# 44 instead of 19 transposes of the identity on TensorE ahead of the first projection

### Which function is being tuned?

```python
def reference(x, ...):                       # x: (1, 2048, 1024) float32
    cos, sin = rope_tables(S, x.dtype)
    h = rms_norm(x, norm_mix_pre)
    z = h @ w_in                             # 1024 -> q 512 | k 128 | v 128 | u 512 | v' 512
    q, k = apply_rope(q, cos, sin), apply_rope(k, cos, sin)
    a_out = window_sink_attention(q, k, v, attn_sinks)       # chunks of 64, window 128
    g_in = gelu(z[..., o3:])
    s_out = spatial_gating(g_in u, g_in v', ...)             # blocks of 128, 4 groups
    mix = concat([rms_norm(a_out), rms_norm(s_out)]) @ w_out
    x = x + rms_norm(mix)
    f = swiglu(rms_norm(x), w_gate, w_up, w_down)            # 1024 -> 2816 -> 1024
    return x + rms_norm(f)
```

### What does the change do?

The loop ahead of the first projection writes 44 transposes in place of 19. Each is 128x128, reads the identity as both operands and writes the same 128 columns of bank T7. Nothing waits for them but TensorE's own next instruction.

```diff
@@ -985,7 +985,7 @@
             e.wait_ge(pool_consts, 3)
-            for _ in range(19):
+            for _ in range(44):
                 e.transpose(T7[:, 0:P], ident[:, :], ident[:, :])
 
             for k in range(KD):
```

### What does the profiler show before the change?

One profiled execution on the slowest core, in us unless ns is written; L12 is line 12 of the kernel. 1 busy time (PEld: TensorE's weight loads), 2 busy tenths in 40 slices (PEclk: granted clock), 3 DMA queues, 4 the chain that ended last, 5 costly groups with the idle time before them and its releaser, 6 DMA issues.

```text
span 283.2 us, 3529 instructions; the slowest of 8 cores (281.7 to 283.2 us)
## 1 busy us (share of the span) xinstructions
PE 269.3 (95%) x1370; PEld 223.6 (79%) x1370; DVE 166.7 (59%) x223; ACT 142.7 (50%) x235; POOL 22.3 (8%) x44
## 2 busy tenths in 40 slices
PE   5699989999999999999999999999999999999992
PEld 5698858877887888888888888888888888888881
DVE  0762798888888856455654664556545299520222
ACT  2856755894675694355344543554445196410100
POOL 1000360113311120000000000000000000000101
PEclk9599999999999999999999999999999999999998
DMA  6999999952363564845836648457475965600011
GB/s 116 332 317 325 308 327 315 338 172 74 98 201 130 167 182 161 249 113 190 238 133 223 156 175 260 95 208 219 153 223 171 275 193 181 218 1 0 2 74 74
DMA packets 16576, 52.30 MB, mean 185 GB/s; under 512 B 2352, under 2 KB 3504, under 8 KB 16560
## 3 DMA queue, kind: packets, MB, share of 16 engines
q1 hardware_dynamic: 16416, 52.07, 59.5%
q10 hardware_dynamic: 144, 0.01, 0.1%
HBM read 51.02 MB, written 1.05 MB: 184 GB/s over the span
## 4 chain that ended last, share of the span: by engine, by line
PE 76%; DMA 6%; ACT 4%; DVE 4%; SPq 4%; POOL 3%; issue 1%; DVEq 0%; POOLq 0%; ACTq 0%
PE S L798 11%; PE S L796 11%; PE S L797 11%; PE V L796 8%; PE V L798 8%; PE V L797 8%; DMA w_raw<-weights 6%; PE Z L798 5%; PE Z L796 5%; PE Z L797 5%; POOL qrot L283 2%; SPq L216 1%; ACT probs L376 1%; DVE ropeB L562 1%; PE KH L972 1%
## 5 line engine op out<-in xcount | busy, mean ns | idle before, releaser
L549 DVE TENSOR_TENSOR w_lo<-w_raw,w_hi 128x1024 fp32r<-128x1024 f32 x78 | 93.2, 1235 | 23.4 <-ACT w_hi L346 23.4
L346 ACT ACTIVATE w_hi<-w_raw 128x1024 fp32r<-128x1024 f32 x78 | 78.3, 1053 | 10.7 <-DMA w_raw<-weights 10.7
L796 PE MATMUL V<-w_hi,h2T_hi 128*128 128x512 f32 x96 | 38.2, 398 | 0.7 <-DVE h2T_lo L680 0.7
L798 PE MATMUL V<-w_hi,h2T_lo 128*128 128x512 f32 x96 | 37.5, 391 | 0.0
L797 PE MATMUL V<-w_lo,h2T_hi 128*128 128x512 f32 x96 | 37.4, 389 | 0.0
L796 PE MATMUL S<-w_hi,h2T_hi 128*128 128x512 f32 x80 | 31.6, 395 | 0.0
L798 PE MATMUL S<-w_hi,h2T_lo 128*128 128x512 f32 x80 | 31.2, 390 | 0.0
L797 PE MATMUL S<-w_lo,h2T_hi 128*128 128x512 f32 x80 | 31.2, 390 | 0.0
L796 PEld LDWEIGHTS V<-w_hi,h2T_hi 128*128 128x128 f32 x96 | 18.0, 188 | 4.9 <-issue 1.1
L798 PEld LDWEIGHTS V<-w_hi,h2T_lo 128*128 128x128 f32 x96 | 18.0, 188 | 3.9
L437 ACT ACTIVATE sil<-V,rstdy 128x256 f32<-128x256 f32 x12 | 5.7, 476 | 30.4 <-PE V L798 30.4
(11 more groups left out here) (191 smaller groups left out, 472.5 us busy)
## 6 DMA issues: line engine op xcount, KB each, us to landing
w_raw<-weights SPq DMA_DIRECT2D x86, 512.0 KB, 6.0
xT<-xt SPq DMA_DIRECT2D x8, 160.0 KB, 7.5
w_raw<-weights SPq DMA_DIRECT2D x4, 256.0 KB, 7.5
xtok<-x_tok SPq DMA_DIRECT2D x2, 512.0 KB, 13.3
out<-y SPq DMA_DIRECT2D x4, 256.0 KB, 2.1
xtok_halo<-x_tok SPq DMA_DIRECT2D x1, 512.0 KB, 15.3
postm<-post_mix SPq DMA_DIRECT2D x1, 512.0 KB, 10.5
postf<-post_ffn SPq DMA_DIRECT2D x1, 512.0 KB, 13.0
```

Of the source, the lines that this page charges most:

```text
L346: ins = e.activation(w_hi[s][:, :], w_raw[s][:, :], ACT.Copy)
L549: e.tensor_tensor(w_lo[s][:, :], w_raw[s][:, :], w_hi[s][:, :].bitcast(F32), ALU.subtract).then_inc(w_split, 1)
L796: e.matmul(out_ap, lhi, rhi, start=start, stop=False)
L798: return e.matmul(out_ap, llo, rhi, start=False, stop=stop)
```

### How fast was the old version?

| what | before |
|---|---|
| time, median of 3 | 285.11 us |
| the profiled execution | 285.36 us, span 283.2 us on core 7, the slowest |
| PE busy | 269.3 us, 95% of the span |
| DVE, ACT, POOL busy | 59%, 50%, 8% |
| granted TensorE clock, mean of core 7 | 0.985 |
| spans of cores 0 to 7 | 282.9, 282.4, 282.1, 282.0, 282.2, 282.8, 281.7, 283.2 us |
| core 1: first Q matmul; first transposes of q; idle before these | 17.43 us; 37.03 us; 0.83 us |
| core 3: the same | 20.17 us; 36.89 us; none |
| core 6: the same | 17.13 us; 36.67 us; 0.84 us |

### What did the forecast say?

The wait for rotated q, set by loads, was taken to bound the start: TensorE arrives at 19.3 + 16.9 = 36.2 us, before 38.16, then every core takes 245.0 to 245.4 us. Forecast 285.1 us, between 284.3 and 286.0.

### What happened to the run time?

The kernel now needs 5.8% more time.

The changed kernel took 301.36 us (median of four executions, 300.77 to 302.05), against 285.05 us of the kernel before: a ratio of 1.058, with an interval of 1.055 to 1.062. In all four executions every core had a mean granted clock of 0.892 to 0.899. Ratios in this text leave out executions in which the clock fell on some of the cores, but where it fell on all of them in every execution, nothing is left out.

A forecast was written before the change was run, and what follows sets the result against it.

The forecast's parts named there:

- the last of the sum: TensorE needs 16.9 us from Q stage start to the wait for rotated q, then 245.0 to 245.4 us to the end.
- The way to a slower kernel that the prediction named: Transposes don't hold the clock: KV stage takes 11.2 us from 10.6, transposes of q start at 38.7 us, giving 285.7 us.
- the 4.08 us that TensorE stood idle ahead of the KV stage are filled: On core 7, the added transposes fill the idle stretch from 5.46 us; TensorE gains 1.4 us there.
- nothing of this reaches the end: Core 7's 1.4 us gain becomes a longer wait ahead of the transposes of q; other cores' losses come out of theirs.
- the Q stage was forecast for 19.3 us: Core 7: 44 transposes at 0.207 us end at 10.6 us, then 8.6 us of KV stage, ending at 19.3 instead of 20.74.
- a loss of about 2 us on cores 1 and 6: Cores 1 and 6, whose Q stage began at 17.43 and 17.13 us, lose about 2 us there, absorbed by later waits.

### Why was the prediction wrong?

The prediction was 285.1 us, no change, and the measurement 301.4.

The step that failed is the last of the sum: that TensorE needs a fixed time from the start of the Q stage, and 245.0 to 245.4 us from the transposes of q to the end (245.5 on core 2). It took the clock as 1.0 once the KV stage was over, as it was in the one profiled execution of the kernel before, and did not weigh that it could be lower behind the change or in another execution (one of the kernel's three had taken 305.43 us). In the profiled execution the granted clock went to 0.81 in the midst of the KV stage, 15.0 us into the span of core 7, and stayed there to about 176 us; the other seven cores did the same within a microsecond or two, and their mean clocks, 0.892 to 0.899, are those of all four executions. A 512-column matmul took 0.2625 us in place of 0.228. From the transposes of q to the end core 7 then needed 298.6 - 37.47 = 261.1 us.

**The main cause of the measured 301.4 us is this fall of the clock to 0.81, for some 161 us, on every core.** It costs 20.8 us behind the start of the Q stage, against 5.1 us that the earlier start and the absorbed waits give back on core 7: 15.7, where the spans differ by 15.4.

The way to a slower kernel that the prediction named, the transposes not holding the clock, was the wrong way round: they brought it up. The KV stage ran at a pitch (from one start to the next) of 0.12 us, full clock, from its start at 9.10 us on core 7, and it was then, with all eight cores in that stage at 2.4 GHz, that the clock fell. The Trainium skill, TensorE: Matmul & The Clock Gate, Part 1, tells of a peak-current limiter that takes a die to 13/16 of its clock once a third core of it runs dense matmuls; the 0.81 of the rows agrees with that figure. The Trainium skill's advice, there too, to budget 13/16 for sustained dense matmuls on all cores would have made the kernel before slow as well, and the eight cores of its profiled execution ran at 0.985 to 0.997.

What held: on core 7 the 4.08 us that TensorE stood idle ahead of the KV stage are filled, the Q stage starts at 18.14 us in place of 20.74, and where the clock stays up, nothing of this reaches the end. One term was mis-sized on the way: the Q stage was forecast for 19.3 us, and for a loss of about 2 us on cores 1 and 6, but the transposes quicken within their row, 44 in 7.82 us and not in 9.1, so that core 1 lost 0.7 us and core 6 gained 0.4. Repeated on two other occasions, the same 44 transposes took 286.0 and 286.2 us, at the upper end of the forecast range and just beyond it, ratios 1.0006 (0.998 to 1.003) and 1.0011 (0.998 to 1.004). In the traced execution of the first of these, what TensorE gains on the slowest core is spent waiting ahead of the transposes of q, 1.24 and 0.38 us for split weights and 0.81 us for the rotated q, and from there to the end it was 245.1 us.

Is the change behind the fall? The counts point that way, without showing it. Cores that end near 299 us, as in the measurement, came up in none of 63 executions of the kernel before and of 20 with 30 transposes, and in 3 of 23 with 44. But in 2 of those 63 cores ran at 0.81 to 0.82 for nearly their whole span, so that the kernel with 19 transposes can fall early as well, and against these 3 of 23 is not a clear difference. How the cores enter the KV stage does change how often the early fall comes: when the 44 were followed by a wait until half of x was split, it came in 7 of 10, on the same chip on which plain 44 had it in 1 of 11, and 44 with three more transposes of the identity behind each step of the KV stage in none of 10. That dense real work of all cores at full clock is what does it, and that the longer warm-up leads there, is a guess that fits some of this. It is not shown: in the one traced execution of the held start, which did not fall, four cores went through part of the KV stage at half clock. Full clock at entry alone is not enough: with 30 transposes all eight cores had it in the execution traced, and the kernel took 285.6 us, with no fall in ten executions. Unbroken work of TensorE is not needed: the held start had breaks of 1.4 to 3.2 us in the execution traced, and fell in most of the others.

What stays open: why it fell on all eight cores in four of four executions at first, and on two or four cores in 3 of 23 later. The traces ahead of 15 us hardly differ: seven cores went through the KV stage without a stall in the first measurement, six in a traced repeat that did not fall. That the chip of the first measurement falls more easily is a guess; which one it was is not on record, and no run is known to have compared 19, 30 and 44 on it. That the falls at 299 us are like the traced one rests on their span and mean clock, and in one of the three later ones the mean clock was 0.917, not 0.89 to 0.90. By itself, a measured ratio of 1.058 is not the price of 25 transposes.

### What carries over to other kernels?

Ahead of any sum by durations, ask at which clock these were taken and what the sum becomes at another: here a fall to 0.81 cost 20.8 us, and the warm-up could remove a wait of 4.08 us at most. Before a few per cent on eight cores are put down to the program, look at the mean granted clock of all cores (0.895 against 0.99 here), and run the same program again elsewhere. A stage that waits further down for something that TensorE doesn't make gives back nothing when TensorE gets there sooner.

### What did the runs show of the hardware that was not expected?

- The clock fell in pairs of cores: 0 and 1 had 0.898 and 0.894 in one execution of the kernel before, and the other six 0.985 or more. Now and then two pairs fell, and in the measurement all four. The Trainium skill, TensorE: Matmul & The Clock Gate, Part 1, speaks of the whole die; the pairs are what was measured.
- In two traces the fall lasted about as long, though it began elsewhere: from 15.0 to some 176 us on core 7 of the kernel after, and from 46.3 to about 206 us on core 2 of a kernel whose first matmuls, those of the KV stage, worked on zeros. TensorE went on at the same work behind it. The Trainium skill, TensorE: Matmul & The Clock Gate, Part 1, has it last while the load lasts; here the load lasted longer. It is not always so long: a mean clock of 0.81 over 319 us, in one execution of the kernel before, leaves room for hardly any time at full clock.
- The clock can drop to 0.5 when a break is already over: with TensorE held for half of x, core 0 began the KV stage at full clock behind 2.57 us of idle time, ran at half clock from 12.3 to 15.7 us, and took 10.2 us for the stage in place of 8.7.
- With weights and x all zero, cores 2 and 3 still fell to a mean of 0.87 in one execution of ten, together with a smaller fall, to 0.96, of cores 0 and 1, which had real data.
